# An expert's gate weights in two transfers of 4 MB instead of four of 2 MB

**Profiler page.** The page is one execution under the profiler, slowest core; times in us unless marked ns, Lnnn a source line. Parts: engine busy times, 40 slices in busy tenths (PEclk is TensorE's granted clock), DMA queues, the critical chain, the costliest instruction groups (busy, mean ns, idle before and its releaser), DMA issues.

```text
span 1330.1 us, 17246 instructions
## 1 busy us (share of the span) xinstructions
PE 1243.8 (94%) x6712; PEld 582.8 (44%) x6712; DVE 350.7 (26%) x881; ACT 222.6 (17%) x479; POOL 16.5 (1%) x26
## 2 busy tenths in 40 slices
PE   6998999999989999898998989999999998989998
PEld 3555767867533333333333324443344332433332
DVE  1553345513662112121111212121121121211113
ACT  2223033420341111111111111011111111111110
POOL 0000000000200000000000000000000000000000
PEclk9999989999989999999999999999999999999999
DMA  9545751179269999999999999998999999999995
GB/s 338 176 137 166 245 182 48 49 247 315 97 257 405 427 429 426 429 430 427 429 429 427 429 429 427 428 421 322 428 430 428 429 429 427 430 428 428 428 427 215
DMA packets 76371, 462.15 MB, mean 347 GB/s; under 512 B 19250, under 2 KB 34210, under 8 KB 51490
## 3 DMA queue, kind: packets, MB, share of 16 engines
q1 hardware_dynamic: 76322, 461.48, 85.6%
HBM read 458.48 MB, written 5.07 MB: 348 GB/s over the span
## 4 chain that ended last, share of the span: by engine, by line
PE 51%; DMA 37%; SPq 7%; DVE 2%; issue 1%; ACT 1%; DVEq 0%; ACTq 0%
DMA arena<-w_down 34%; PE banks L1215 12%; PE banks L1142 12%; PE banks L573 5%; SPq L1926 3%; PE banks L523 2%; PE banks L747 2%; PE banks L1336 2%; PE banks L1172 2%; DMA arena<-w_gu 2%; PE banks L1121 2%; SPq L235 1%; PE banks L1081 1%; PE banks L623 1%; SPq L262 1%
## 5 line engine op out<-in xcount | busy, mean ns | idle before, releaser
L1142 PE MATMUL banks<-arena 128*64 128x512 f32 x1984 | 442.6, 596 | 27.3 <-DMA arena<-w_gu 27.3
L1142 PEld LDWEIGHTS banks<-arena 128*64 128x64 f32 x1984 | 138.5, 137 | 303.1 <-issue 240.9
L1215 PE MATMUL banks<-arena 128*64 128x512 f32 x1056 | 236.1, 594 | 12.4 <-DMA arena<-w_down 12.4
L1272 DVE TENSOR_SCALAR arena<-banks 128x512 f32<-128x512 f32 x33 | 22.8, 692 | 474.1 <-PE banks L1142 445.6
L1215 PEld LDWEIGHTS banks<-arena 128*64 128x64 f32 x1056 | 73.7, 137 | 156.2 <-issue 121.7
L1245 ACT ACTIVATE arena<-arena 128x512 f32<-128x512 f32 x33 | 20.8, 630 | 541.4 <-DVE arena L1272 541.4
L1298 DVE TENSOR_TENSOR arena<-banks,arena 128x528 f32<-128x528 f32 x64 | 45.3, 708 | 177.6 <-PE banks L1121 177.6
L1989 PE MATMUL banks<-arena 128*128 128x512 f32 (+1 forms) x192 | 80.4, 578 | 0.0
L573 PE MATMUL banks<-arena 128*128 128x264 f32 x256 | 62.4, 399 | 0.5 <-ACT arena L786 0.5
L1121 PE MATMUL banks<-arena 128*128 128x264 f32 x256 | 61.2, 392 | 0.0
L1241 ACT COPY arena<-banks 128x512 f32<-128x512 f32 x33 | 19.3, 585 | 220.5 <-PE banks L1103 220.4
(11 more groups left out here) (338 smaller groups left out, 936.4 us busy)
## 6 DMA issues: line engine op xcount, KB each, us to landing
arena<-w_gu SPq DMA_DIRECT2D x128, 2048.0 KB, 23.9
arena<-w_down SPq DMA_DIRECT2D x64, 2048.0 KB, 24.6
arena<-w_in SPq DMA_DIRECT2D x9, 2048.0 KB, 11.6
arena<-cache_moba_k SPq DMA_DIRECT2D x16, 256.0 KB, 2.7
arena<-cache_moba_v SPq DMA_DIRECT2D x16, 256.0 KB, 2.7
arena<-w_out SPq DMA_DIRECT2D x2, 2048.0 KB, 11.3
arena<-cmp_w_k SPq DMA_DIRECT2D x1, 2048.0 KB, 9.1
arena<-cmp_w_v SPq DMA_DIRECT2D x1, 2048.0 KB, 15.7
```

What stands on the lines that cost most here:

```text
L1142: mm = nc.tensor.matmul(banks[64 * x:64 * x + 64, BG + b, :], xgT[:, c % 4, 64 * (c // 4):64 * (c // 4) + 64], w[:, D * b + 512 * x:D * b ...
L1215: mm = nc.tensor.matmul(banks[64 * x:64 * x + 64, BY, :], product[:, c, 64 * part:64 * part + 64], w[:, 512 * x:512 * x + 512], start=Fals ...
```

**Old kernel.**

- time, three runs: 1329.08, 1330.0, 1341.65 us; median 1330.0 us
- profiled execution: 1331.93 us, of it 1330.1 us span from the first to the last instruction
- TensorE busy: 1243.8 us, 94% of the span
- DVE, ACT, POOL busy: 350.7, 222.6, 16.5 us
- read from HBM: 458.48 MB
- transfers of `w_gu`: 128 of 2 MB, 23.9 us from issue to landing (median)
- transfers of `w_down`: 64 of 2 MB, 24.6 us from issue to landing (median)
- mean granted TensorE clock: 0.990 of full speed

**Computes.**

```
xn = rms_norm(x)                                     # 264 x 1024
top_v, top_e = lax.top_k(xn @ w_router + b_router, 4)
gates = softmax(top_v)
h = xn[tok] @ w_gu[e] + b_gu[e]                      # w_gu[e]: 1024 x 2048, 8 MB
gate = minimum(h[:, :1024], 7);  up = clip(h[:, 1024:], -7, 7)
y = ((up + 1) * gate * sigmoid(1.702 * gate)) @ w_down[e] + b_down[e]   # w_down[e]: 1024 x 1024, 4 MB
out[tok] += y * gates
```

**Change tried.** The four gate transfers of a pass become two, each of 4 MB over two neighbouring slots (`load_gate_half`), and four neighbouring rows lie in a partition, 32 KB in one piece. SP issues the first half when `used` has counted two slots and the second when `gu` has counted. TensorE waits twice in a `gate_up`, ahead of slot 0 and ahead of slot 2. `turn_rows` picks every fourth column. Pass 0 and pass 32 still come by slots, pass 0 with the new order of rows; down weights are loaded as before. `load_gate_slots` is the old function, kept for a loop that runs only when an expert has still more tokens.

```diff
             if s < 4:
-                src = t["w_gu"][e].rearrange("(s p c) n -> s p c n", p=P, c=2)[s]
+                src = t["w_gu"][e].rearrange("(x p y c) n -> x y p c n", p=P, y=2, c=2)[s // 2, s % 2]
...
+        def load_gate_half(eng, e, x):
+            first = expert_slot(2 * x)
+            assert first + 1 < RING
+            src = t["w_gu"][e].rearrange("(x p c) n -> x p (c n)", p=P, c=4)[x]
+            eng.dma_start(at(SLOT * first, 2 * SLOT), src).then_inc(ring_in[first], 16)
...
         def ring_value(s, place):
+            if s in (1, 3) and not (isinstance(place, int) and place == 0):
+                place = place - (NEXP - 2)
             return 16 * place + 16 + dense_count[expert_slot(s)]
...
             for k in range(4):
-                first = 2 * P * (k // 2) + k % 2
-                mm = nc.tensor.transpose(banks[:, BT, P * k:P * k + P], xg[:, first:first + 2 * P - 1:2], ident)
+                mm = nc.tensor.transpose(banks[:, BT, P * k:P * k + P], xg[:, k:k + 4 * P - 3:4], ident)
...
-                if c % 2 == 0:
+                if c % (2 if where is not None or first_place else 4) == 0:
                     pe.wait_ge(ring_in[s], ring_value(to, nth))
...
         def load_gate_up(sp, e, done):
+            sp.wait_ge(S["used"], 3 * done - 1)
+            load_gate_half(sp, e, 0)
+            sp.wait_ge(S["gu"], done)
+            load_gate_half(sp, e, 1)
+
+        def load_gate_slots(sp, e, done):
             for s in range(4):
...
-            for s in range(4):
-                if s < 3:
-                    sp.wait_ge(S["used"], 3 * TWICE + 2 * s + 2)
-                else:
-                    sp.wait_ge(S["gu"], TWICE + 2)
-                load_expert_slot(sp, e, s)
+            sp.wait_ge(S["used"], 3 * TWICE + 4)
+            load_gate_half(sp, e, 0)
+            sp.wait_ge(S["gu"], TWICE + 2)
+            load_gate_half(sp, e, 1)
```

More of the change, by code:

```diff
@@ L1124, in gate_up @@
         def gate_up(pe, q, place, half, scattered=None, between=None, where=None):
+            first_place = isinstance(place, int) and place == 0
             pe.wait_ge(S["xtkept"], q + 1)
@@ L1165, in gate_up_twice @@
                 s = expert_slot(c // 2)
-                if c % 2 == 0:
+                if c % 4 == 0:
                     pe.wait_ge(ring_in[s], ring_value(c // 2, place))
@@ L1542, in experts_sp @@
                         sp.wait_ge(S["ydone"], k + PASSES)
-                        load_gate_up(sp, e, k + PASSES)
+                        load_gate_slots(sp, e, k + PASSES)
                         load_down(sp, e, k + PASSES)
```

**Effect.** The edit cost 0.84% of the run time.

The changed kernel takes **1343.72 us** (median of 16 runs, 1340.98 to 1347.73) beside 1331.57 us for the kernel before in the same rounds: a ratio of 1.0084 [1.0070, 1.0098], which is 11.2 us; the two medians lie 12.2 us apart. The forecast was 1340 us, in a range of 1331 to 1350, with "within 1%" as the likeliest case. The profiled execution took 1344.98 us with a span of 1343.2.

The account below looks back on a forecast made before the run. DMA engines bound the kernel up to 824 us and from 1044.48 us, TensorE at first and around the double pass. 3.4 - 2.2 + 3.5 + 4.2 - 1.7 + 2.8 = 10.0 us on 1331.9, forecast 1340 us, range 1331 to 1350.

Parts of the forecast that it names:

- Step 1: First start of the stream, passes 1 and 2: halves issued later, landing later, +3.4 us, bounds 2.6 and 3.9.
- Step 2: Gates up to pass 15: 32 KB pieces save 0.15 us a pass, -2.2 us; waits of 5.3 us a pair.
- Step 3: End of first DMA phase, 824 us: TensorE further behind the stream, +3.5 us; double pass 4.7 us later.
- Step 4: Second start, pass 20, around 920 us: second half lands at 949.1, 8.9 late, 4.2 us of it new.
- Step 5: Gates of passes 21 to 31: the faster rate again, 0.15 us a pass, -1.7 us.
- Step 6: The end, passes 31 and 32: TensorE again 3.5 us further behind, pass 32 without its waits, +2.8 us.
- What cost nothing: Turning by four columns, at most 0.1 us a pass, covered by waits; SP issues two transfers fewer; DVE, ACT, POOL untouched.
- The slow rival: TensorE's clock falls at the plain pass's 2.84 us wait; two falls a pair cost 1.7 us: 1349 us, chance 0.09.
- The other signs: Traces expected if right: first issue, DMA period, GB/s, two waits, late double pass, hole of 5 us, late last gate slot.
- A price per transfer: Rival: transfers cost by their number, 2.8 us less on about 18 passes, 50 us in all: 1290 us, chance 0.05.
- No gain in rate: Rival: pieces still move as 16 KB, so the rate terms fall away: 1344 us, chance 0.13.
- A double gain: Rival: twice the gain in rate, or TensorE not further behind: 1334 to 1336 us, chance 0.15.

Follow-up runs that it names:

- e3: Changed kernel with passes 1 and 2 loaded by slots of 2 MB, all else in halves: 1344.43 us, ratio 1.0089.
- e5: Changed kernel with passes 15 and 31 loaded by slots of 2 MB, all else in halves: 1343.24 us, ratio 1.0064.
- e6: Changed kernel with passes 1, 2, 15, 18, 19, 20 and 31 by slots of 2 MB, the others in halves: 1334.85 us, ratio 1.0005.
- e7: Changed kernel with four useless matmuls ahead of the wait for the second half in the loops' plain passes: 1348.53 us, ratio 1.0109.
- e10: Changed kernel with passes 1, 2, 18, 19 and 20 by slots of 2 MB: 1336.55 us, ratio 1.0018.
- e2: Changed kernel's two 4 MB transfers a pass, but in pieces of 16 KB with the old order of rows: 1349.86 us, ratio 1.0136.
- e1: Changed kernel's new row order and turning, with the old four transfers of 2 MB and four waits: 1331.07 us, ratio 1.0009.
- e9: Changed kernel with slots 0 and 1 in transfers of 2 MB, only slots 2 and 3 in one of 4 MB: 1346.09 us, ratio 1.0092.
- e4: Changed kernel with passes 18, 19 and 20 loaded by slots of 2 MB, all else in halves: 1342.47 us, ratio 1.0087.
- e8: e6 with a pair of useless matmuls in each of the two 0.7 us gaps ahead of the double pass: 1335.25 us, ratio 1.0022.

**Why the prediction was right, step by step.**

| step | predicted | measured, by the table |
|---|---|---|
| 1, 2: stream late at pass 15 | 3.4 - 2.2 = +1.2 | 6.9 - 4.9 = +2.0 |
| 3: TensorE further behind at the double pass | +3.5 | 6.2 - 2.0 = +4.2 |
| 4, 5: second start and rate, to pass 31 | 4.2 - 1.7 = +2.5 | 13.2 - 4.9 - 6.2 = +2.1 |
| 6: the end | +2.8 | 11.4 - 8.3 = +3.1 |
| sum | +10.0 | +11.4 |

The mechanism held, and the sum came out small. In part the agreement is luck. In steps 4 and 5 two errors offset each other: the second start cost 11.5 - 6.2 = 5.3 us and not 4.2, and a lead of the old stream, which the prediction had put at nothing, took some of that back. And none of the clock's falls, which were not forecast, hit a place where the changed kernel would have kept the loss to the end, as they did in e3, e5, e6 and e7.

**Step 1** held in its mechanism and was a little small. The issues came where they were forecast (392.50 less the 1.5 us by which this execution was late anyway is 391.0, the forecast near 391). But a half that finds the queue empty or nearly so took 13.4 and 14.6 us to land, and not 12.4. At pass 7 the stream was 3.1 us late, with some 0.9 of the rate's gain already in it, so the start cost about 4.0, a little above the bound of 3.9. (The prediction's own working gives 424.6 - 421.26 = 3.3, not 3.4.) e3 and e10 show it from the other side.

**Step 2** was right: 8.0 to 6.9 in eight passes is 0.14 us a pass, for 0.15. Pieces of 32 KB do move faster, by about the amount that halving the 9.2 ns per piece gave, and e2 shows that it is the piece.

**Step 3** was right in kind and 0.7 us small. e5 shows that half of it hangs on pass 15: from pass 14 to the double pass e5 gains 2.8 us, the changed kernel 0.7. The other 2.1 us (4.9 - 2.8) stay, and e6 keeps as much. In both traces TensorE waits for no transfer in pass 15; its last wait is for pass 14's second half (2.63 us), which still comes in 4 MB. No run of a kernel by halves has pass 14 by slots.

**Step 4** was right in kind: the hole at 925 us is there, and pass 20's second half landed at 953.2 - 1.5 = 951.7 us, 2.6 later than forecast, 1.5 of it because TensorE was 6.2 us late and not 4.7, the rest because the second half landed 953.2 - 942.2 = 11.0 us behind the first and not 9.7. Of these 11.5 us against before, 9.0 are left at pass 25 (13.9 - 4.9): before, the stream had a lead there, since its chain comes to a DMA wait only at 1044.48.

**Step 5** came to 0.7 us from pass 25 to pass 31, 0.12 a pass for 0.15.

**Step 6** was right, 3.1 for 2.8.

**What cost nothing**: the turning and the row order (e1). SP's issues came as soon as their slots were free.

**The clock** was forecast wrongly. I expected 1.00 throughout, and a clock below 1 after 400 us was one of the prediction's own signs of being wrong. It fell once in most pairs, mostly behind the wait of about 2.6 us and now and then behind that of 1.75 at the start of the scatter pass. The slow rival was right that "one fall a pair is swallowed": the pair takes 58.44 us with the fall, and e7 without the fall stands no earlier. Its price was twice the measured one: 3.5 us a fall forecast, 1.5 to 1.7 measured. At that price even two falls, 3.4 us, would fit into the spare 5.3 us of a pair, so its 1349 us does not follow. What the prediction did not see is that a fall costs its full 1.5 to 1.7 us where TensorE itself sets the pace: in the experiments in pass 15, the double pass, pass 30's second half and pass 31's `down`. In pass 1 it shows at first (416.03, 8.78 us for 32 matmuls, and +4.4 at pass 2 against +2.8 in e7, where the fall came ahead of the wait, in the first half, and the wait shrank to 0.92 us), but at pass 7 the two stand at 8.0 and 8.2. The Trainium skill (TensorE: Matmul & The Clock Gate, HAM oscillation) tells of a clock that falls at a wait for a transfer ahead of each burst. The trace agrees on the fall (0.57 behind 2.64 us) and differs on the cost wherever the transfers set the pace.

**The other signs.** The issue near 391 us, the period (29.22 us a pass for 29.2), the hole before pass 20's first half, the late double pass (6.2 us for some 5) and the late last gate slot (11.4 for 10) came as forecast, the GB/s nearly so (430 for 431 to 432); of the two waits the one of 2.8 us measured 2.63 and the one of 2.0 us 1.75, or next to nothing behind a fall.

**The other rivals** are out. A price per transfer would have shown as a shorter pair in e2, which has as few transfers and 58.77 us. No gain in rate is e2 itself, and the forecast for it lay 4 us above the changed kernel; the last gate matmul says 4.9. A double gain would have made the pair 58.1 us (58.73 less twice 0.30), and TensorE did come to stand further behind.

**Still open**: why the same two gaps of 0.73 and 0.72 us ahead of the double pass bring the clock down in e3, e5, e6, e7 and e9 and not in the kernel before, after, e1, e2, e4, e8 (where they are filled) and e10; likewise the gaps of 1.76 and 1.88 us at the end, which do it in e4 and e10 and not in the kernel before and after. One regularity: of the kernels by halves, after, e2, e4 and e10 had a fall in pass 14 and a fast double pass, e3, e5, e6 and e7 no fall in pass 14 and a slow one. e9 had both, so it is no rule, and no run set the one to move the other. By the traces it is what makes e3's gain vanish, and not e10's.

**What to carry to other kernels.**

Where a ring of buffers feeds a saturated queue, ask of a joining of two transfers what it costs each time the stream starts from an empty queue, and each time TensorE must finish behind it. In this kernel it cost nothing in the steady state, 4 or 5 us at a start and 3 or 4 at an end: count those starts and ends before counting transfers. Ask what the larger transfer gains by its pieces, per pass, and hold it against the starts; here 0.14 us in each pass. Small transfers at the edges and large ones between, as in e6, took the loss away here but did not beat the kernel before; whoever tries it should look at what a short gap does to the clock where nothing else hides it.

**What the runs showed of the hardware that I had not expected.**

- Pieces of 32 KB made the pair 0.5% shorter than pieces of 16 KB, 58.44 us for 58.73, with eight of its twelve 2 MB moved that way; for the pieces themselves that is some 0.7%, an estimate from these two numbers.
- The clock fell behind gaps as short as 0.73 and 0.72 us with four transposes between them (granted clock 0.66 over the 5 us behind them in e6), and in other kernels the same gaps left it at full speed. In e8, with extra matmuls in the gaps, it stayed up (27.64 us for 29.36), in one trace.
- A 4 MB transfer took from 12.1 to 13.4 us to land from an empty queue and 14.6 behind the rest of another one; the 2 MB ones of the earlier trace rows took 7.5 to 11.0.
